# Attention's end written out per engine, later strip loads and earlier additions of squares in a two-layer diffusion backbone

**Trace summary.** One profiled execution on the slowest core, in us unless ns is written; L12 is line 12 of the kernel. 1 busy time (PEld: TensorE's weight loads), 2 busy tenths in 40 slices (PEclk: granted clock), 3 DMA queues, 4 the chain that ended last, 5 costly groups with the idle time before them and its releaser, 6 DMA issues.

```text
span 1263.2 us, 15710 instructions
## 1 busy us (share of the span) xinstructions
PE 1189.4 (94%) x6088; PEld 960.7 (76%) x6088; DVE 808.1 (64%) x933; ACT 587.0 (46%) x673; POOL 31.7 (3%) x64
## 2 busy tenths in 40 slices
PE   4899989889999999999998988879999999999997
PEld 2576656676888888888877866878888888888885
DVE  2736467536555544233236776567888989889997
ACT  3423148524222211222224437557766667767762
POOL 0000000000111000000000000000000000000000
PEclk8899999899999999999998999979999999999999
DMA  9764610274555462232231340439989989989981
GB/s 366 273 229 165 233 34 2 87 281 131 201 174 208 165 215 87 84 99 100 100 100 57 110 134 2 175 134 356 340 333 339 369 314 339 366 308 355 366 332 36
DMA packets 95687, 255.71 MB, mean 202 GB/s; under 512 B 6350, under 2 KB 55686, under 8 KB 91526
## 3 DMA queue, kind: packets, MB, share of 16 engines
q1 hardware_dynamic: 86224, 212.77, 47.0%
q0 software_dynamic: 8064, 41.95, 8.7%
q10 hardware_dynamic: 1334, 0.13, 0.1%
HBM read 253.77 MB, written 1.05 MB: 202 GB/s over the span
## 4 chain that ended last, share of the span: by engine, by line
PE 81%; DVE 9%; ACT 4%; DMA 3%; issue 2%; ACTq 0%; DVEq 0%
PE ps L312 23%; PE ps L314 23%; PE ps L313 23%; DMA raw<-in_w_out_dram 2%; DVE wl L283 2%; DMA router<-in_moe_router_dram 1%; PE ps L844 1%; PE ps L877 1%; PE ps L1362 1%; PE ps L446 1%; PE ps L861 1%; DVE mwl L1346 1%; ACT wh L277 1%; DVE mx L936 1%; PE ps L1400 1%
## 5 line engine op out<-in xcount | busy, mean ns | idle before, releaser
L1346 DVE TENSOR_TENSOR mwl<-mraw,mwh 128x2816 fp32r<-128x2816 f32 (+1 forms) x96 | 294.6, 3087 | 35.2 <-ACT mwh L1339 35.1
L312 PE MATMUL ps<-xh,wh 128*128 128x512 f32 (+1 forms) x768 | 286.4, 373 | 17.2 <-DVE xl L711 6.7
L313 PE MATMUL ps<-xl,wh 128*128 128x512 f32 (+1 forms) x768 | 281.8, 367 | 0.0
L314 PE MATMUL ps<-xh,wl 128*128 128x512 f32 (+1 forms) x768 | 281.7, 367 | 0.0
L1339 ACT ACTIVATE mwh<-mraw 128x2816 fp32r<-128x2816 f32 (+1 forms) x96 | 245.7, 2561 | 72.2 <-PE ps L314 72.2
L283 DVE TENSOR_TENSOR wl<-raw,wh 128x2048 fp32r<-128x2048 f32 x59 | 135.1, 2290 | 188.2 <-ACT wh L277 188.1
L312 PEld LDWEIGHTS ps<-xh,wh 128*128 128x128 f32 x768 | 147.8, 192 | 51.6 <-issue 21.5
L314 PEld LDWEIGHTS ps<-xh,wl 128*128 128x128 f32 x768 | 147.4, 192 | 23.3
L313 PEld LDWEIGHTS ps<-xl,wh 128*128 128x128 f32 x768 | 147.8, 192 | 22.4 <-issue 0.2
L277 ACT ACTIVATE wh<-raw 128x2048 fp32r<-128x2048 f32 x59 | 112.5, 1907 | 102.4 <-PE ps L314 93.3
L312 PE MATMUL ps<-mwh,xg_h 128*128 128x512 f32 (+1 forms) x384 | 144.9, 377 | 1.9 <-DVE hg L1591 1.6
(11 more groups left out here) (253 smaller groups left out, 1342.7 us busy)
## 6 DMA issues: line engine op xcount, KB each, us to landing
mraw<-in_moe_w_dram SPq DMA_DIRECT2D x128, 704.0 KB, 6.4
raw<-in_ffn_w_dram SPq DMA_DIRECT2D x33, 1024.0 KB, 5.3
mraw<-in_moe_w_dram SPq DMA_DIRECT2D x24, 1024.0 KB, 6.2
mraw<-in_moe_w_dram SPq DMA_DIRECT2D x40, 512.0 KB, 7.4
strip_w<-in_w_ada_dram POOLq DMA_DIRECT2D x19, 1024.0 KB, 7.0
raw<-in_w_in_dram SPq DMA_DIRECT2D x18, 1024.0 KB, 5.3
ada<-in_w_ada_dram POOLq DMA_DIRECT2D x32, 512.0 KB, 4.9
raw<-in_w_out_dram SPq DMA_DIRECT2D x8, 1024.0 KB, 5.3
```

The costliest lines, as they stand in the source:

```text
L312: pe.matmul(out_ap, lh, rh, start=first, stop=False)
L313: pe.matmul(out_ap, lh, rl, start=False, stop=False)
L314: return pe.matmul(out_ap, ll, rh, start=False, stop=last)
L1346: dve.tensor_tensor(mwl[:, m_slot(c), 0:n], mraw[:, m_slot(c), 0:n], mwh[:, c % 3, 0:n], ALU.subtract).then_inc(sem("mlo"), 1)
```

**Old kernel.**

| | us |
|---|---|
| median of 3 runs (1260.66 to 1264.89) | 1263.43 |
| the profiled execution, its own time | 1265.15 |
| the profiled execution, its span | 1263.2 |
| TensorE matmul busy | 1189.4 (94%) |
| VectorE busy | 808.1 (64%) |
| ScalarE busy | 587.0 (46%) |
| mean granted TensorE clock | 0.971 |

**Computes.**

```python
for layer in range(DEPTH):
    xn = modulate(rmsnorm(h, norm1_g[layer]), sh1, sc1)
    bg, cg, hu, q, k, v = mixer_inputs(xn, w_in[layer], q_norm_g[layer], k_norm_g[layer])
    ...
    y_conv = short_gated_conv(bg, cg, hu, conv_w[layer])
    y_attn = window_attention(q, k, v, kc, vc, attn_sink[layer])
    # merge_groups:
    y = concatenate([rmsnorm(y_conv, g_conv), rmsnorm(y_attn, g_attn)]) @ w_out[layer]
    h = h + g1 * y
    ...
    xn2 = modulate(rmsnorm(h, norm2_g[layer]), sh2, sc2)
    h = h + g2 * channel_mixer(...)   # layer 0: SwiGLU, layer 1: top 2 of 8 experts
```

**Patch.**

- The attention loop ends with the last unit (one turn more on TensorE). What followed in its extra turns is written out in order for each engine: `values_*`, `turn_*`, `den_dve`, `roots_act`, `conv_spread_pe`, `blocks_pe`, `parts_act`, `parts_dve`. The squares and sums of the convolution half stand two turns earlier.
- The attention half of y is turned into four whole PSUM banks (4 to 7, one for each group of 128 channels) for all blocks before the output projection; its halves are then made with 4 operations on ScalarE and 4 on VectorE at full width, instead of 4 on each for every block. No transposes stand inside `gemm_first` any more. The spread of the convolution's norm goes to another bank.
- Strip loads 2 and 3 of `layer_1_load` wait for the first chunk of the output projection of layer 0, 4 and 5 for the second, 6 and 7 for the third; before, 4 and 5 waited for the first and 6 and 7 for the second, and 0 to 3 went at once.
- In the norm ahead of layer 1, `norm_add` no longer waits for earlier sums. In layer 1's second norm, the addition of pair 2 and the diagonals of g2 come ahead of the first expert split `m_lo`.

```diff
--- before.py
+++ after.py
@@ -584,7 +584,7 @@
         def norm_add(dve, key, p):
             q = 2 * key[0] + key[1]
             dve.wait_ge(sem("sq"), KT * q + 2 * p + 2)
-            if p >= 2:
+            if p >= 2 and key != (1, 0):
                 dve.wait_ge(sem("sq_sum"), KT // 2 * (q - 1) + p - 1)
             dve.tensor_tensor(pair_sum(key, p), square_of(key, 2 * p), square_of(key, 2 * p + 1), ALU.add).then_inc(
                 sem("sq_used"), 1)
@@ -828,10 +828,65 @@
         def score_bank(u):
             return (0, 1, 5)[u % 3]
+        def values_pe(pe, layer, p):
+            us = units(layer)
+            if p < 0:
+                return
+            hd, b = us[2 * p]
+            g = hd // (HEADS // N_KV)
+            k0, k1 = unit_keys(b)
+            for r in range(2):
+                pe.wait_ge(pt_sem(layer, r), p + 1)
+            if p == 0:
+                pe.wait_ge(sem("vtok"), layer + 1)
+            else:
+                pe.wait_ge(sem("ot"), NU // 2 * layer + p)
+            for i in range(k1 - k0):
+                for r in range(2):
+                    last = pe.matmul(ps[r * HD:(r + 1) * HD, 4, 0:P], vtok[:, k0 + i, g * HD:(g + 1) * HD],
+                                     pt[:, r, i * P:(i + 1) * P], start=i == 0, stop=i == k1 - k0 - 1)
+            last.then_inc(sem("o_ps"), 1)
+        def turn_pe(pe, layer, p):
+            if p < 0:
+                return
+            pe.wait_ge(sem("ot"), NU // 2 * layer + p + 1)
+            if p >= 1:
+                pe.wait_ge(sem("o"), NU * layer + 2 * p)
+            elif layer:
+                pe.wait_ge(sem("mod_out"), 5)
+            pe.transpose(ps[:, 6, 0:P], turned[:, p % 2, :], ident).then_inc(sem("o_turn"), 1)
+        def values_act(act, layer, p):
+            if p < 0:
+                return
+            act.wait_ge(sem("o_ps"), NU // 2 * layer + p + 1)
+            if p >= 2:
+                act.wait_ge(sem("o_turn"), NU // 2 * layer + p - 1)
+            act.activation(turned[:, p % 2, :], ps[:, 4, 0:P], ACT.Copy).then_inc(sem("ot"), 1)
+        def turn_act(act, layer, p):
+            if p < 0:
+                return
+            act.wait_ge(sem("o_turn"), NU // 2 * layer + p + 1)
+            act.wait_ge(sem("rden"), NU // 2 * layer + p + 1)
+            for v in (2 * p, 2 * p + 1):
+                hd, b = units(layer)[v]
+                c = v % 2 * HD
+                act.activation(otok[:, b, hd * HD:(hd + 1) * HD], ps[:, 6, c:c + HD], ACT.Copy,
+                               scale=rden[:, v:v + 1]).then_inc(sem("o"), 1)
+        def den_dve(dve, layer, p):
+            v = 2 * p
+            dve.wait_ge(sem("es"), NU // 2 * layer + p + 1)
+            dve.tensor_tensor(rden[:, v:v + 2], rsum[:, v:v + 2], esink[:, v:v + 2], ALU.add).then_inc(sem("den"), 1)
+            dve.wait_ge(sem("den"), NU // 2 * layer + p + 1)
+            dve.reciprocal(rden[:, v:v + 2], rden[:, v:v + 2]).then_inc(sem("rden"), 1)
         def att_pe(pe, layer):
             us = units(layer)
             pe.wait_ge(sem("kd"), 2 * layer + 2)
-            for u in range(len(us) + AFTER):
+            for u in range(len(us) + 1):
                 if u < len(us) and u % 2 == 0:
                     b = us[u][1]
                     k0, k1 = unit_keys(b)
@@ -861,39 +916,22 @@
                         last = pe.transpose(ps[:, 2 + v % 2, i * P:(i + 1) * P], pm[:, v % 4, i * P:(i + 1) * P],
                                             ident)
                     last.then_inc(sem("pt_ps"), 1)
-                p = u // 2 - 2
-                if u % 2 == 0 and 0 <= p < len(us) // 2:
...
+                if u % 2 == 0:
+                    values_pe(pe, layer, u // 2 - 2)
+                    turn_pe(pe, layer, u // 2 - 3)
                 if u == 2 and layer:
                     mod_cols(pe, 4)
-                own_norms_pe(pe, layer, u - SHIFT)
+                conv_sum_pe(pe, layer, u - SHIFT)
+            n = len(us) // 2
+            values_pe(pe, layer, n - 1)
+            turn_pe(pe, layer, n - 2)
+            conv_spread_pe(pe, layer)
+            turn_pe(pe, layer, n - 1)
+            blocks_pe(pe, layer)
         def att_act(act, layer):
             us = units(layer)
-            for u in range(len(us) + AFTER):
+            for u in range(len(us)):
                 if u < len(us):
                     hd, b = us[u]
                     k0, k1 = unit_keys(b)
@@ -906,29 +944,25 @@
                     if u % 2:
                         act.wait_ge(sem("negm"), negm_count(layer, u) + 1)
                         act.activation(esink[:, u - 1:u + 1], esink[:, u - 1:u + 1], ACT.Exp).then_inc(sem("es"), 1)
-                if 2 <= u < len(us) + 2 and u % 2 == 0:
+                if u >= 2 and u % 2 == 0:
                     pt_copy(act, layer, u - 2, lambda o, i: act.activation(o, i, ACT.Copy))
-                p = (u - 5) // 2
-                if u % 2 and 0 <= p < len(us) // 2:
...
+                if u % 2:
+                    values_act(act, layer, (u - 5) // 2)
+                    turn_act(act, layer, (u - 7) // 2)
+                conv_square_act(act, layer, u - SHIFT)
+            n = len(us) // 2
+            roots_act(act, layer)
+            pt_copy(act, layer, len(us) - 2, lambda o, i: act.activation(o, i, ACT.Copy))
+            values_act(act, layer, n - 2)
+            turn_act(act, layer, n - 3)
+            values_act(act, layer, n - 1)
+            turn_act(act, layer, n - 2)
+            turn_act(act, layer, n - 1)
+            parts_act(act, layer)
         def att_dve(dve, layer):
             us = units(layer)
-            for u in range(len(us) + AFTER):
+            for u in range(len(us)):
                 if u < len(us):
                     hd, b = us[u]
                     k0, k1 = unit_keys(b)
@@ -944,14 +978,8 @@
                         dve.wait_ge(sem("negm"), negm_count(layer, u))
                         dve.tensor_tensor(esink[:, u - 1:u + 1], negm[:, u - 1:u + 1], nsink[:, i - 1:i + 1],
                                           ALU.subtract).then_inc(sem("negm"), 1)
-                p = u // 2 - 1
-                if u % 2 == 0 and 0 <= p < len(us) // 2:
...
+                if u and u % 2 == 0:
+                    den_dve(dve, layer, u // 2 - 1)
                 if 3 <= u < len(us) + 2 and u % 2:
                     pt_copy(dve, layer, u - 2, dve.tensor_copy)
                 if u == 2 and layer:
@@ -959,7 +987,9 @@
                 done = 5 * len(CONV_AT)
                 for step in range(done + conv_rate(layer) * u, min(done + conv_rate(layer) * (u + 1), 5 * CT)):
                     conv_step(dve, layer, step // 5, step % 5)
-                own_norms_dve(dve, layer, u - SHIFT)
+            den_dve(dve, layer, len(us) // 2 - 1)
+            pt_copy(dve, layer, len(us) - 1, dve.tensor_copy)
+            parts_dve(dve, layer)
@@ -990,66 +1020,54 @@
         SHIFT = 4
-        AFTER = 7 + SHIFT
         def conv_at(layer, u):
-            return u + -5 * CT // conv_rate(layer) - (2 if layer == 0 else 0)
-        ROOT_AT = CT + 2
...
+            return u - (20 if layer == 0 else 5)
+        def ends_block(layer, u):
+            b, at_unit = divmod(u - 1, HEADS)
+            return b - 1 if at_unit == 0 and 1 <= b < width(layer) // P else None
+        def block_square(act, layer, b):
+            act.wait_ge(sem("o"), NU * layer + HEADS * (b + 1))
+            act.activation(std[:, 1, :], otok[:, b, :], ACT.Square, accum_out=osq[:, 0, b:b + 1]).then_inc(
+                sem(f"osq{layer}"), 1)
+        def block_root(act, layer, b0, b1):
+            act.wait_ge(sem(f"osq{layer}"), b1)
+            act.activation(osq[:, 2, b0:b1], osq[:, 0, b0:b1], ACT.Sqrt, bias=eps, scale=1.0 / D_CONV).then_inc(
+                sem(f"ostd{layer}"), 1)
+        def conv_square_act(act, layer, u):
             w, v = width(layer), conv_at(layer, u)
             if 0 <= v < CT:
                 act.wait_ge(sem("cv"), 5 * CT * layer + 5 * (v + 1))
                 if v >= 2:
                     act.wait_ge(sem("cv_ss"), (CT + 1) * layer + v - 1)
                 act.activation(tmp[:, v % 2, 0:w], z[:, 2 * CT + v, 0:w], ACT.Square).then_inc(sem("cv_sq"), 1)
-            nb = w // P
-            if v == ROOT_AT:
...
+            b = ends_block(layer, u)
             if b is not None:
-                act.wait_ge(sem("o"), NU * layer + HEADS * (b + 1))
-                act.activation(std[:, 1, :], otok[:, b, :], ACT.Square, accum_out=osq[:, 0, b:b + 1]).then_inc(
...
+                block_square(act, layer, b)
+        def roots_act(act, layer):
+            nb = width(layer) // P
+            act.wait_ge(sem("cv_ss"), (CT + 1) * layer + CT)
+            act.activation(osq[:, 2, NBLK:NBLK + nb], ps[:, NORM_BANK, 0:nb], ACT.Sqrt, bias=eps,
+                           scale=1.0 / D_CONV).then_inc(sem("cv_std"), 1)
+            block_root(act, layer, 0, nb - 1)
+        def parts_act(act, layer):
```

(100 more changed lines are left out.)

43 lines of the change are left out of this document (removed).

**After the run.** Run time went down by 1.2%.

The changed kernel took 1249.33 us (median of 4 runs, 1243.5 to 1252.07) beside 1264.16 us (4 runs) for the kernel before: a ratio of 0.9881, 95% interval 0.9849 to 0.9914.

The account below looks back on a forecast made before the run. TensorE was taken to fill nearly all the time outside its waits, so closed idle stretches show in the end. 4 + 3.5 + 3.7 + 1.1 + 2 = 14.3 us, one given back: 1250 us, 1244 to 1257 in 8 of 10 cases.

Parts of the forecast that it names:

- the 1 us given back for the clock: Taken off the 14.3 us sum of gains: one us for a clock that stays low after shorter pauses.
- Strip loads: Layer 0's last w_out chunk, late beside eight 1 MB strip loads, lands in time with two at a time: 3.7 us.
- Layer 0's end of attention: Output projection starts near 231 instead of 235.4; with the transposes and the wait inside the product added: 4 us.
- Layer 1's end of attention: Projection start after 2.71 us of waiting, second chunk waiting longer still for its weights' halves: 3.5 us.
- Norm ahead of layer 1: Norm between the layers: sums of three pairs end near 667.2, the fourth came at 668.26: 1.1 us.
- Second norm of layer 1: 1.65 us of diagonals and an addition leave the stretch behind the last chunk: 2 us.
- The experts: Expert stage: keeps TensorE full and starts earlier, with its loads; no separate gain counted.
- The forecast's way to slower: Transposes and full-width copies in one chain; strips beside feed-forward loads: some 4 us each, near 1270 us; slower 0.04.

**Why the forecast of 1250 us held, and which of its terms did not.**

The time came out at 1249.3 us against 1250, and the direction was right. The main cause is what the forecast named: closed pauses of TensorE in and around the two output projections. The stretch of layer 0's attention and projection gave 5.7 us and the one from layer 1's attention through its projection 3.6 us, 9.3 of the 13.0 us between the two profiles. The largest single part is the strip loads: with them alone held back the kernel went from 1263.3 to 1257.8 us. The total holds partly by luck. Three of the forecast's terms were mis-sized: the strips gave 1.7 us more than forecast, layer 0's end nearly 4 less, the second norm 1.1 less in this profile; 1.4 us that no term named and the 1 us given back for the clock made up most of that.

**Strip loads: right mechanism, too small (3.7 us forecast, 5.4 us measured).** Before, six of the eight 1 MB strip loads were issued within 3 us of the last `w_out` load, which landed after 24.8 us; TensorE stood still for 3.8 us. Held back, the load took 10.7 us (14.4 in the run with this alone) and the pause was gone. The stretch up to the end of the projection fell by 5.36 us in that run. The forecast counted the pause and left out what followed it: the chunk behind it ran its first matmuls 0.43 us apart (1.2 GHz) instead of 0.23 us (2.4 GHz) and took 12.6 us, where it took 11.3 with the strips held. The Trainium skill, "DMA: Bandwidth & Descriptors", section "Queues, rings and completion order", says that each DMA engine goes round-robin between the queue rows it has work for, packet by packet. The trace agrees in effect: a load on SyncE's queue was stretched to 24.8 us by strips on GpSimd's, and regained its speed when they were spaced.

**Layer 0's end of attention: 4 us forecast, nothing left that the times show.** The order itself is shorter: from the last exponential's start to the first matmul of the projection 13.2 us before and 11.0 after. The forecast's own walk put this start 4 us sooner (235.4 to near 231) and then added the transposes and the wait inside the product, and still said 4; with an attention of equal length ahead of it the start came 2.2 us sooner, and the product gave the rest. But in both profiles of the changed kernel TensorE's clock fell to half while attention still ran (216.5 and 218.5 us, against 224.4 before) and stayed there until 237 and 239. The attention ahead of the last exponential took 56.8 and 57.7 us there, against 52.8 before. That is about as much as the tail's 2.2 us and the product's 2.3 gave together (it had no transposes and no wait in it any more). Beside the kernel before with only its strips held, the stretch was 0.4 us shorter in one profile and 0.6 longer in the other. With layer 0's old end put back the kernel took 1247.8 us, and the ratio to before was the same 0.988. With the new end and the convolution's sums two turns later, where the kernel before has them, the clock fell at 224.6, as it did in the kernel before with only its strips held; between these two, which differ here in the order alone and had half clock for 10.2 us each behind the fall, the stretch fell from 114.2 to 110.5 us. The times agree: 1244.0 us (1242.5 to 1245.8), against 1247.3 to 1249.3 with the old end. So the term was sized rightly, at 3.7 us, for an equal clock. The step that failed is the one that gave back a single microsecond for the clock after shorter pauses: it looked behind pauses, and the loss was in the busy stretch ahead of them. Why the clock fell sooner there stays open. It is not the place of the sums as such: with them two turns earlier still it fell at 228.2 us. And both profiles with the early fall are of the kernel's slowest executions, so that what a typical one loses there is not shown.

**Layer 1's end of attention: right (3.5 us forecast, 3.6 us measured).** From the last exponentials to the first expert split 33.8 us before and 30.2 us after; every kernel with the new end had 30.2 to 30.3, every one without it 33.8 to 34.5. The clock doesn't make this difference: in two of the five profiles with the new end it was at half as the projection began, and in three it wasn't. One reading of the forecast was wrong, that TensorE waits longer still ahead of the second chunk than the 2.71 us ahead of the first: it waited 0.67 us there before and 1.14 after. What moved is the chain to that chunk's weights. Their low halves began 17.5 us behind the start of the last exponential before and 14.0 after, the 3.6 us of the whole. This is the change's steadiest gain.

**Norm ahead of layer 1: about right (1.1 us forecast, 1.3 us in the profile).** In all five profiles with this and the held strips the stretch took 13.4 us, in two without this change 14.2 and 14.7; with the norms' changes alone it was 11.8, as there the clock stayed full for longer.

**Second norm of layer 1: 2 us forecast, 0.9 us in this profile, up to 4.0 in others.** The diagonals and the addition did leave the path. What was left depended on the clock: the 16 matmuls for g2 took 3.4 us in the changed kernel's first profile and 1.8 us in its second, and the stretch 25.9 and 24.3 us; with layer 0's old end, and with later sums, it took 22.9 and 22.8 us, the clock full until the router, against 26.8 before. With the norms' changes alone the kernel took 4.8 us less (3.2 to 6.4).

**What came on top.** The profile of before had 1.4 us more in the units of layer 1's attention than that of after. It is not the change's: the kernel before with only its strips held lacked it too, with another place for the half clock.

**The experts: right.** From the first gather to the end every kernel took 421 to 422 us, so all that was gained ahead of it arrived at the end. The forecast's way to slower, transposes and wide copies in one chain, is visible (16 transposes took 3.7 us at half clock, right ahead of the projection) but didn't outweigh the shorter chain in front. Its other half, strips that land beside the first loads of the feed-forward network, cost nothing: the network took 372.0 us before and after.

**What to carry to other kernels.**

A load that lands late beside bulk prefetches is repaired by tying each prefetch to a step of the work that it accompanies; count the time behind the pause too, as TensorE resumed at half clock. A shorter order of small operations is worth its traced wait only where the clock falls at the same step, so compare stretches cut at the same events, look at the granted clock in each, and profile a variant twice before believing a term of 1 to 4 us. Where all engines shared one loop index, writing the tail out in each engine's own order paid 3.6 us in one layer; in the other it was worth as much at an equal clock, and nothing that showed in the change as made.

**What the runs showed of the hardware.**

TensorE's granted clock fell to half, 1.2 GHz, in a stretch where the engine was hardly ever idle: ahead of the fall at 216.5 us it was busy for 3.43 us of 206 to 210 and 3.74 us of 210 to 214, and all of the time from 213 us to the fall, with short matmuls, 128x1 and 128x128 among them. With this order of the end the fall came at 216.5 and 218.5 us in two profiles of one kernel, at 224.6 with 32 of its small instructions two turns later, and at 228.2 with them two turns earlier: not in the order of their places. Half clock then lasted until just behind the first matmuls of the projection (235 to 239 us). In every profile with the old order it fell between 223.9 and 225.4 us.

One kernel's executions differ by as much as this: 1243.4 to 1252.7 us, the shorter with the higher mean clock (0.984 and 0.971 at the ends). The Trainium skill, "TensorE: Matmul & The Clock Gate", section "What's actually happening", calls the number of slow matmuls run-variable for one and the same kernel. The times agree with it, and so do the two profiles, though in layer 0 the clock fell at the same step in both: the 16 small matmuls for g2 took 3.4 us in one and 1.8 us in the other.
